# Projection of p among the moment products, and the last gate columns as two groups of 256

**Trace summary.** The page is one execution under the profiler, slowest core; times in us unless marked ns, Lnnn a source line. Parts: engine busy times, 40 slices in busy tenths (PEclk is TensorE's granted clock), DMA queues, the critical chain, the costliest instruction groups (busy, mean ns, idle before and its releaser), DMA issues.

```text
span 846.6 us, 10257 instructions; the slowest of 8 cores (844.0 to 847.1 us)
## 1 busy us (share of the span) xinstructions
PE 819.7 (97%) x3906; PEld 672.1 (79%) x3906; DVE 524.0 (62%) x726; ACT 413.5 (49%) x588; POOL 45.6 (5%) x53
## 2 busy tenths in 40 slices
PE   8999999999999999999999999999999999999993
PEld 7787888888887888887788888888888888766771
DVE  4866656354446446775665755667777536768795
ACT  6644545242345434444545544547544244647764
POOL 1000000000000000000010110000334010000000
PEclk9999999999999999999999999999999999999997
DMA  8753363323229132553464454465662476589991
GB/s 258 262 136 108 118 152 95 125 75 100 81 94 276 48 100 99 199 173 125 152 199 139 144 188 148 139 210 188 190 219 100 162 231 233 189 262 324 333 334 51
DMA packets 39200, 143.08 MB, mean 169 GB/s; under 512 B 4528, under 2 KB 4528, under 8 KB 38768
## 3 DMA queue, kind: packets, MB, share of 16 engines
q1 hardware_dynamic: 37008, 133.22, 48.6%
q0 software_dynamic: 2144, 9.21, 3.9%
HBM read 141.36 MB, written 1.05 MB: 168 GB/s over the span
## 4 chain that ended last, share of the span: by engine, by line
PE 77%; DVE 9%; ACT 6%; DMA 4%; issue 3%; SPq 0%; ACTq 0%; DVEq 0%
PE acc L621 15%; PE acc L623 14%; PE acc L622 14%; PE own L621 7%; PE own L623 7%; PE own L622 7%; DVE w_lo L1190 3%; ACT w_hi L945 3%; DMA raw<-in_slabs 2%; DMA arena<-in_slabs 2%; PE tr L830 1%; PE tr L729 1%; PE st L739 1%; DVE u_lo L1197 1%; DVE u_lo L1190 1%
## 5 line engine op out<-in xcount | busy, mean ns | idle before, releaser
L1190 DVE TENSOR_TENSOR w_lo<-raw,w_hi 128x1024 fp32r<-128x1024 f32 x133 | 163.6, 1239 | 114.3 <-ACT w_hi L945 113.6
L621 PE MATMUL acc<-u_hi,w_lo 128*128 128x512 f32 x536 | 211.5, 395 | 5.2 <-ACT w_hi L945 2.0
L623 PE MATMUL acc<-u_hi,w_hi 128*128 128x512 f32 x536 | 208.8, 390 | 0.0
L622 PE MATMUL acc<-u_lo,w_hi 128*128 128x512 f32 x536 | 208.7, 389 | 0.0
L945 ACT CAST w_hi<-raw 128x1024 fp32r<-128x1024 f32 x133 | 138.3, 1046 | 74.5 <-PE acc L623 40.8
L621 PEld LDWEIGHTS acc<-u_hi,w_lo 128*128 128x128 f32 x536 | 100.6, 188 | 29.5 <-issue 6.0
L623 PEld LDWEIGHTS acc<-u_hi,w_hi 128*128 128x128 f32 x536 | 100.6, 188 | 21.2
L622 PEld LDWEIGHTS acc<-u_lo,w_hi 128*128 128x128 f32 x536 | 100.7, 188 | 20.8 <-issue 0.7
L1190 DVE TENSOR_TENSOR w_lo<-arena,w_hi 128x1024 fp32r<-128x1024 f32 x59 | 72.7, 1238 | 26.8 <-ACT w_hi L945 26.4
L621 PE MATMUL own<-u_hi,w_lo 128*128 128x512 f32 x192 | 75.8, 395 | 0.0
L623 PE MATMUL own<-u_hi,w_hi 128*128 128x512 f32 x192 | 74.8, 390 | 0.0
(11 more groups left out here) (269 smaller groups left out, 1174.2 us busy)
## 6 DMA issues: line engine op xcount, KB each, us to landing
raw<-in_slabs SPq DMA_DIRECT2D x148, 512.0 KB, 4.7
arena<-in_slabs SPq DMA_DIRECT2D x72, 512.0 KB, 5.7
raw<-in_x_feat SPq DMA_DIRECT2D x12, 512.0 KB, 7.1
arena<-in_x_tok POOLq DMA_DIRECT2D x8, 512.0 KB, 8.8
arena<-in_x_moment SPq DMA_DIRECT2D x8, 512.0 KB, 5.2
raw<-in_x_moment SPq DMA_DIRECT2D x8, 512.0 KB, 4.9
arena<-in_x_feat SPq DMA_DIRECT2D x4, 512.0 KB, 8.4
arena<-in_rows POOLq DMA_DIRECT2D x2, 1024.0 KB, 11.4
```

Of the source, the lines that this page charges most:

```text
L621: mm(ps, s_lo, m_hi, start=start, stop=False)
L622: mm(ps, s_hi, m_lo, start=False, stop=False)
L623: return mm(ps, s_hi, m_hi, start=False, stop=stop)
L1190: v.tensor_tensor(lo, raw_for(w), hi.bitcast(F32), ALU.subtract).then_inc(lo_done, 1)
```

**Old kernel.**

| | us |
|---|---|
| time, median of 3 executions | 957.87 (850.21 to 965.45) |
| the profiled execution, its own time | 849.45 |
| its span, core 3 (the slowest) | 847.1 |
| spans of the 8 cores | 844.0 to 847.1 |
| TensorE busy, share of the span | 97% |
| VectorE busy | 62% |
| ScalarE busy | 49% |

**Task.**

```python
h = x                                        # (1, 1024, 2048) f32
u = rms_norm(h, norm_mix_w)
proj = u @ w_in                              # q, f, i, z of 8 HGRN2 heads; q, k, v, z of 4 GLA heads
...
o_h = chunk_gated_linear_attention(...)      # 8 heads, state 128x128
o_g = chunk_gated_linear_attention(...)      # 4 heads, dk 128, dv 256
y = concatenate([y_h, y_g]) @ w_out          # 2048 x 2048
h = h + y
e = rms_norm(p @ ple_proj, ple_norm_w)       # p: (1024, 256), ple_proj: 256 x 2048
gate = sigmoid(rms_norm(h, ple_gate_norm_w) @ ple_gate_w + ple_gate_b)   # 2048 x 2048
h = h + gate * e
out = rms_norm(h, final_norm_w)
```

**Patch.** The four pieces of the projection of p ("E") move from between O and T into the moment rounds 12 to 15, one behind each round, with banks of their own (the two that O takes later); p is loaded and split earlier, the parts lie in buffers of their own, and the squares of e and its row factor move among the first pieces of O. The last group of 512 gate columns is computed as two groups of 256: its first four pieces finish columns 1,536 to 1,791 over all rows, the last four finish columns 1,792 to 2,047 in another bank. Each of the two goes through the gate steps by itself. In the last group the steps of the groups before stand ahead of the splits of the pieces. The sum of squares of all but the last 256 columns is taken beforehand, the last Newton step has three instructions instead of four, and of the last scalings three are on VectorE and one on ScalarE, which stores its own columns. Cut to its core:

```diff
+
+def fin_piece(c):
+
+    return ("T", 3, c, 1) if c < NGRP - 1 else ("T", 1 if c == NGRP - 1 else 3, NGRP - 1, 1)
+
+
+def fin_cols(c):
+
+    return slice(c * G, (c + 1) * G) if c < NGRP - 1 else slice((NGRP - 1) * G + (c - NGRP + 1) * G // 2, (NGRP - 1) * G + (c - NGRP + 2) * G // 2)
+
+
+def last_rows(q, j):
+
+    return [4 * kq + 2 * j + kk for kq in (q % 2, q % 2 + 2) for kk in range(2)]

...
         order += {0: [("state", 1, NH - 1), ("dg", 0), ("dg", 1), ("bB", 6)], 1: [("bC", 6), ("lvP", 1), ("lvA", 0)],
-                  9: [("qb",)], 10: [("oh",)], 11: [("osq", 0)], 12: [("onorm", 0)], 13: [("oy", 0)]}.get(f, [])
+                  9: [("qb",)], 10: [("oh",)], 11: [("psplit",), ("osq", 0)], 12: [("onorm", 0)], 13: [("oy", 0)]}.get(f, [])
         if 2 <= f < 2 + LEVELS:
...
             order.append(("lvB", f - 2))
+        if f >= KT - NGRP:
+            piece(("E", f - KT + NGRP))
+            order.append(("ecopy", f - KT + NGRP))
         for j in ([] if f < 2 else [(f - 2) // 2] if f % 2 == 0 else [KT // 2 - 2, KT // 2 - 1] if f == KT - 1 else []):
...
-    steps = {0: [("osq", 1)], 1: [("onorm", 1)], 3: [("psplit",)], 4: [("oy", 1)],
+    steps = {0: [("osq", 1)], 1: [("onorm", 1)], 4: [("oy", 1)],
+             5: [("esq", 0), ("esq", 1)], 6: [("esq", 2), ("esq", 3)], 7: [("erms",)],
              8: [("ytr", 2), ("ytrF", 2)], 9: [("ytrH", 2)], 10: [("ytr", 3), ("ytrF", 3), ("ytrL", 2)], 11: [("ytrH", 3)],
              12: [("ytrL", 3)]}
     at = 0
@@ -213,27 +232,24 @@
             if g and kq >= 2:
                 order += {(2, 0): [("hadd", g - 1)] + ([("htrL", g - 2)] if g > 1 else []), (2, 1): [("hsq", g - 1)],
                           (3, 0): [("htr", g - 1), ("htrF", g - 1)], (3, 1): [("htrH", g - 1)]}[kq, j]
-    for g in range(NGRP):
-        piece(("E", g))
-        order.append(("ecopy", g))
-        order += {0: [("hadd", 3), ("htrL", 2)], 1: [("hsq", 3)], 2: [("htr", 3), ("htrF", 3)], 3: [("htrH", 3)]}[g]
-    steps = {0: [("htrL", 3)], 2: [("hrms",)], 3: [("esq", 0)], 4: [("esq", 1)], 5: [("esq", 2)], 6: [("esq", 3)],
-             8: [("erms",)], 9: [("escale", 0)], 14: [("escale", 1)], 17: [("escale", 2)], 22: [("escale", 3)]}
+    steps = {0: [("hadd", 3), ("htrL", 2)], 1: [("hsq", 3), ("htr", 3), ("htrF", 3)], 2: [("htrH", 3)], 3: [("htrL", 3)],
+             4: [("hrms",)], 9: [("escale", 0)], 14: [("escale", 1)], 17: [("escale", 2)], 22: [("escale", 3)]}
     at = 0
     for g in range(NGRP):
         for kq in range(4):
             for j in range(2):
+                if g == NGRP - 1:
+                    order += {0: [("finS", 2), ("finW", 1)], 1: [("finB", 2), ("finC", 2)], 2: [("finQ", 2)], 4: [("finZ", 3), ("finS", 3)],
+                              5: [("finB", 3), ("finC", 3)], 6: [("finQ", 3), ("finW", 2)]}.get(at % 8, [])
                 piece(("T", kq, g, j))
                 order += steps.get(at, [])
-                if g:
-                    order += [[], [("finS", g - 1)], [], [("finB", g - 1)], [("finE", g - 1)], [],
-                              [("finC", g - 1)], [("finQ", g - 1)]][at % 8]
-                if g > 1 and at % 8 == 2:
-                    order.append(("finW", g - 2))
+                if 0 < g < NGRP - 1:
+                    order += {1: [("finS", g - 1)], 3: [("finB", g - 1)], 4: [("finC", g - 1)], 6: [("finQ", g - 1)]}.get(at % 8, [])
+                    if g > 1 and at % 8 == 2:
+                        order.append(("finW", g - 2))
                 at += 1
-        order.append(("finZ", g))
-    order += [("finS", NGRP - 1), ("finW", NGRP - 2)] + [(step, NGRP - 1) for step in ("finB", "finE", "finC", "finQ")]
-    order += [("end",)]
+        order.append(("finZ", g if g < NGRP - 1 else NGRP))
+    order += [("finS", NGRP), ("finW", NGRP - 1), ("finB", NGRP), ("fsum",), ("finC", NGRP), ("finQ", NGRP), ("end",)]
...
+        p_t = unit(14)[:, 0:PLE]
+        p_hi_at, p_lo_at = glr_all[:, 0:PLE], glr_all[:, PLE:2 * PLE]
+        e_tok = [run[:, 0:G], unit(9), unit(39), unit(31)]
...
+        e_ps = [st_ps, misc]
...
+        def fin_part(bufs, c):
+
+            return bufs[c % 2] if c < NGRP - 1 else bufs[c % 2][:, 0:G // 2]
+
+        def fin_bank(c):
+
+            return co[c][:, :] if c < NGRP - 1 else (co[NGRP - 1] if c == NGRP - 1 else own_ps[0])[:, 0:G // 2]
...
+            def last_group(w, q, j):
+
+                ps = fin_bank(NGRP - 1 + q // 2)
+                for n, k in enumerate(last_rows(q, j)):
+                    if w in WHOLE:
+                        r = whole_row(k)
+                        ins = mm(ps, h_whole[:, r * P:r * P + P], raw_at(RAW_NO["w", w])[:, n * 256:n * 256 + 256],
+                                 start=False, stop=k == KT - 1)
+                    else:
+                        ins = passes(ps, u_hi[:, k, H_COLS], u_lo[:, k, H_COLS], *weights(w, n * 256, n * 256 + 256), k == 0, False)
+                return ins
...
                     if g == 0:
                         pe.wait_ge(p_hi, 1)
                         pe.wait_ge(p_lo, 1)
-                        pe.wait_ge(y_ready, 2)
+                        pe.wait_ge(state_added, PASSES * NH)
+                        kg_here(pe)
                     if g >= 2:
                         pe.wait_ge(e_copied, g - 1)
                     wait_piece(w)
                     for k in range(2):
-                        last = passes(own_ps[g % 2][:, :], u_hi[:, k, P_COLS], u_lo[:, k, P_COLS], *weights(w, k * G, k * G + G),
+                        last = passes(e_ps[g % 2][:, :], p_hi_at[:, k * P:k * P + P], p_lo_at[:, k * P:k * P + P], *weights(w, k * G, k * G + G),
                                       k == 0, k == 1)
                     last.then_inc(piece_done, 1)
...
+                    if g == NGRP - 1:
+                        if kq == 2 and j == 0:
+                            pe.wait_ge(e_copied, NGRP)
+                        last = last_group(w, kq, j)
                     last.then_inc(piece_done, 1)
...
-                    act.wait_ge(t_w, NGRP)
-                    for g in (1, 3):
-                        cols = slice(g * G, (g + 1) * G)
-                        A(h_tok[:, cols], h_tok[:, cols], ACT.Copy, scale=r_f).then_inc(out_ready[1], 1)
+                    act.wait_ge(t_w, 2)
+                    cols = slice(G, 2 * G)
+                    A(h_tok[:, cols], h_tok[:, cols], ACT.Copy, scale=r_f).then_inc(out_scaled, 1)
+                    act.wait_ge(out_scaled, 1)
+                    nc.scalar.dma_start(out[:, cols], h_tok[:, cols]).then_inc(out_stored, 16)
...
+                elif kind == "fsum":
+                    vec_e.wait_ge(f_four, 1)
+                    chain(v.reduce_sum(n_sum, f_ss[:, 0:NGRP], axis=mybir.AxisListType.X))
+                    chain(v.tensor_scalar(f_part, n_sum, 1.0 / D, EPS, ALU.mult, ALU.add))
                 elif kind == "finW":
                     times_final(e[1])
                 elif kind == "end":
+                    times_final(NGRP)
                     vec_e.wait_ge(t_sq, 1)
-                    mean_square(f_ss)
-                    times_final(NGRP - 1)
-                    row_factor(3, r_f).then_inc(rf_ready, 1)
+                    v.tensor_scalar(n_var, f_ss[:, NGRP:NGRP + 1], 1.0 / D, f_part, ALU.mult, ALU.add).then_inc(nvar_ready, 1)
+                    vec_e.wait_ge(nvar_ready, 3)
+                    vec_e.wait_ge(ny_ready, 3)
+                    chain(v.scalar_tensor_tensor(out=n_tmp, in0=r_f, scalar=n_var, in1=r_f, op0=ALU.mult, op1=ALU.mult))
+                    chain(v.tensor_scalar(n_tmp, n_tmp, -0.5, 1.5, ALU.mult, ALU.add))
+                    v.tensor_tensor(r_f, r_f, n_tmp, ALU.mult).then_inc(rf_ready, 1)
                     vec_e.wait_ge(rf_ready, 1)
-                    vec_e.wait_ge(t_w, NGRP)
-                    for g in (0, 2):
+                    vec_e.wait_ge(t_w, NGRP + 1)
+                    for g in (0, 2, 3):
                         cols = slice(g * G, (g + 1) * G)
-                        v.tensor_scalar(h_tok[:, cols], h_tok[:, cols], r_f, None, ALU.mult).then_inc(out_ready[0], 1)
+                        v.tensor_scalar(h_tok[:, cols], h_tok[:, cols], r_f, None, ALU.mult).then_inc(out_ready, 1)
...
```

More of the change, by code:

```diff
@@ L336, in build @@
         o_ss, o_var, o_r, o_tmp = (small[:, 16 + 12 * q:28 + 12 * q] for q in range(4))
-        h_ss, e_ss, f_ss = small[:, 64:68], small[:, 68:72], small[:, 72:76]
+        h_ss, e_ss, f_ss, f_part = small[:, 64:68], small[:, 68:72], small[:, 102:107], small[:, 107:108]
         r_h, r_e, r_f = small[:, 76:77], small[:, 77:78], small[:, 78:79]
@@ L368, in build @@
         h_tok = unit(19, 4)
-        p_t = unit(31)[:, 0:PLE]
-        e_tok = unit(4, 4)
+        p_t = unit(14)[:, 0:PLE]
+        p_hi_at, p_lo_at = glr_all[:, 0:PLE], glr_all[:, PLE:2 * PLE]
+        e_tok = [run[:, 0:G], unit(9), unit(39), unit(31)]
         plew, gateb = unit(10, 4), unit(32, 4)
@@ L374, in build @@
         t_tmp = [unit(17), unit(18)]
```

(89 more changed lines are left out.)

**Outcome.** Change in run time: +0.71%.

The changed kernel takes 855.85 us (median of 5) where the kernel before takes 850.21: the ratio is 1.0071, with a 95% interval of 1.0058 to 1.0084, so it is 6 us slower. The profiled execution of the changed kernel took 856.46 us; its slowest core is core 5, with a span of 854.7 us.

A forecast was written before the change was run, and what follows sets the result against it. It took the 13.50 us chain behind TensorE's last matmul, overlapped by nothing, as the larger part to gain from. From 849.45 us, 0.5 + 2.2 + 0.4 + 0.2 - 0.5, near 2.8 us, gave 846.8 us, range 843 to 852.

The forecast's parts named there:

- The projection of p costs in its new place what it cost in the old, and a wait of 0.5 us for an eviction goes: Last moment rounds: TensorE already fully busy, so the four pieces cost the same; the old place's 0.5 us bank wait disappears.
- Passes of 256 columns cost like half a pass of 512: Gate products: twice as many passes of 256 columns cost about what those of 512 do, at most a few tenths more.
- The nine steps behind the last matmul get shorter by 2.2 us: Behind TensorE's last matmul: halved columns save 0.22 us on five ScalarE steps and 0.28 on four VectorE steps.
- The Newton step: End chain: an addition replaces the mean square's reduction, and the final weight's multiplication leaves the Newton step's way; 0.4 us saved.
- the store from another queue: At the kernel's end, after the last scalings: storing from another queue saves 0.2 us.
- The steps of the third group and of the first 256 columns crowd VectorE at the end and hand 0.5 us to it: Last 12 us of VectorE: the third group and first half of the last crowd it, possibly costing the end 0.5 us.
- The way to the other side that was named: Around the moved projection: late p, evictions binding splits and unfilled transposes idle TensorE three to six us, giving 852 us.

**Why the prediction was wrong.**

The forecast was 846.8 us, some 3 us faster (its sum of 2.8 us off 849.45 gives 846.65); the changed kernel took 855.85 us, 6 us slower than before. **The main cause** is the order in the last group of gate columns: the gate steps of earlier groups stand ahead of the splits of the last pieces of weights. (In a split, ScalarE rounds a piece to its high part and VectorE subtracts to get the low part; TensorE needs both.) The gate steps pass from VectorE to ScalarE and back, and whichever engine is not at work on them waits instead of splitting. TensorE then waits for splits, 5.1 us in the last group on the slowest core (0.5, 0.8, 1.9 and 2.0 us at four of its pieces), and the group's stage takes 20.6 us in the mean of the cores instead of 14.0. With this order alone put into the kernel before, with no other part of the change, the stage took 21.1 us and the time was 858 us, where the kernel before took 852.7 in the middle of its executions on the same chip. With the steps of the last group moved behind the splits in the changed kernel, the stage fell to 15.2 us and the time to 1.0027 of before (1.0013 to 1.0042); with the steps of the second and third group put back as well, the stage was 14.0 us, and the time 1.0012 of before (0.9999 to 1.0025).

Point by point:

- **The projection of p costs in its new place what it cost in the old, and a wait of 0.5 us for an eviction goes: right so far, but no gain came of it.** The stretch of the last moment rounds became longer by 5.46 us in the mean of the cores, and the one from the output projection to the gate product shorter by 4.68 us only; the predicted gain of 0.5 us is a loss of 0.8 us (of 0.2 us beside the kernel with the order alone, where the projection also stands in its old place). The four pieces had filled the time ahead of the last transposes of the residual: there TensorE waited on no core before, and now it waits for VectorE's addition on all, 0.4 to 2.0 us and 1.2 in the mean. Less the 0.5 us that went, this is a loss of 0.7 us; that it is the whole difference was not tried. With the move alone, the kernel's time was 0.9994 of before (0.9967 to 1.0022).
- **Passes of 256 columns cost like half a pass of 512: right.** They start 0.12 us apart at full clock, those of 512 columns 0.23, and with the gate steps behind the splits the last group took 13.96 us in two groups of 256, where it took 14.03 in one of 512.
- **The nine steps behind the last matmul get shorter by 2.2 us: right for the steps, but half of the cores do not get all of it.** A step on 128x256 takes 419 ns on ScalarE and 427 on VectorE, where those on 128x512 took 630 and 692. From the last matmul to the sum of squares it was 6.4 us before, and 4.4 after on the four cores where TensorE's clock had fallen. On the four where it stayed at 1.00 it was 5.0: there TensorE ends earlier, and the first step starts 0.7 us after it, behind the chain of the first 256 columns. The Newton step saved 0.2 us, not 0.4, and the store from another queue 0.1 us, not 0.2 (6.1 us from the scaling to the end before, 6.0 after). In the mean of the cores the whole stretch fell from 14.17 to 12.20 us.
- **The steps of the third group and of the first 256 columns crowd VectorE at the end and hand 0.5 us to it: this is the step that failed,** in size and in place. The prediction looked at VectorE alone, took the 0.5 us from no row, and looked for the cost at the end of the chain. It is not busy time that costs, it is the order: in the last group of the changed kernel VectorE is busy 13.4 of 20.4 us and ScalarE 10.6, and still TensorE waits for both. The cost was 6.6 us of TensorE's time, thirteen times the term, and more than all gains. The order stands in the diff: the gate steps are added to the list ahead of the call of piece(), which first adds a split.
- **The way to the other side that was named, a late load of p and the lost filling of the last transposes, 852 us: not the one that came.** The lost filling is there, with the 1.2 us above, but the kernel with the move alone was not slower. The slower time came by the order, and the loss was larger.

Why the order costs is seen in the kernel before, which had no room for it. On its slowest core the last two splits were ready at 828.66 and 829.80 us, and the pieces that needed them started at 828.80 and 830.27, so 0.1 and 0.5 us were to spare; on the other seven cores TensorE already waited 0.2 us for a split in this group.

```profile
827.43 1.23 DVE L1190 TENSOR_TENSOR u_lo<-raw,u_hi 128x1024 fp32r<-128x1024 f32 x1
828.58 1.22 DVE L1190 TENSOR_TENSOR w_lo<-raw,w_hi 128x1024 fp32r<-128x1024 f32 x1
```

```profile
828.80 0.48 PE L621 MATMUL acc<-u_hi,u_lo 128*128 128x512 f32 x1
...
830.27 0.39 PE L621 MATMUL acc<-w_hi,u_lo 128*128 128x512 f32 x1
```

In the changed kernel ScalarE's split at 831.65 us stands behind a softplus that could not start before 829.78 and the last one, at 835.11, behind an exponential that waited 1.89 us for VectorE, while the data of both pieces had been there since 828. Each engine took its steps in the order of its list. The Trainium skill says so in "PSUM — Partial Sum Buffer", section "Engine vs sequencer instructions": "ScalarE/VectorE/GpSimdE queues are strict FIFO." The trace agrees: in neither of these idle times, 1.96 us ahead of the softplus and 1.89 us ahead of the exponential, did ScalarE take the split that stood behind the waiting step.

A smaller part of the loss is the granted clock of TensorE. On the slowest core it fell at 835.3 us, 1.2 us after the end of the gap of 1.85 us, and was at half, the lower of its two levels (1.2 instead of 2.4 GHz), from 836 to 842 us; the passes of 256 columns started 0.21 us apart instead of 0.12. In the changed kernel the stage took 21.1 to 22.1 us on the four cores where the clock fell and 19.7 on the four where it stayed at 1.00. With idle matmuls in both gaps the clock stayed at 1.00 on all, and the stage took 19.7 us in the mean; the time of that kernel, 1.0051 of before (1.0032 to 1.0071), is not told apart from that of the changed one, 1.0071 (1.0058 to 1.0084).

The new order also had a use, which is why undoing it does not give the forecast: with the steps behind the splits, the stretch behind the last matmul grew from 12.2 to 15.3 us, since on core 2 the last 256 columns' first step then started 2.9 us after the last matmul, behind the chains of the other groups. With the steps among the second and third group's pieces put back too, the end still took 15.1 us, against 14.2 before. So the 2 us that the shorter chain of the last 256 columns saves are lost behind the splits, where the extra chain of the first 256 stands in its way; ahead of the splits they stay, and TensorE loses more. An order that gains was not looked for.

The sizes of the steps could be read off before: for f32 operands of two tensors, the Trainium skill in "VectorE: DVE Perf Modes", section "The TRN2 errata — SBUF-src ops pay a fixed extra latency per instruction", gives (N+151)/0.96 ns, by which an estimate for 256 columns is 424 ns and for 512 columns 691; the traces agree with 426 and 692 for finC. By the traces, the fixed part of such a step is 0.16 us (twice 426 ns at 256 columns less 692 at 512), which is why halving the columns took only 0.27 us off a step, and why a second chain of half size costs more than half of the first.

**What to carry to other kernels.**

Where two engines prepare the operands of a third, their place in the list can be worth more than their busy time: before a chain that goes back and forth between them is put ahead of the work that feeds the third, count for each step the wait for the other engine, and compare the sum with the lead of the prepared work. Here that lead was 0.1 to 0.5 us and the order cost 6.6 us. Splitting the last group shortens the last chain but adds a chain of its own; with the added chain behind the splits it gained nothing here.

**What was not expected of the hardware.**

After waits of about 2 us in the last group the granted clock of TensorE fell to half on some cores and not on others of the same execution. It was 0.50 in the window from 830 to 834 us on core 1, from 834 to 838 on core 2, from 836 to 842 on core 5 and from 838 to 840 on core 0; on cores 3, 4, 6 and 7 it was 1.00 until the last matmul, though TensorE's waits in stage d were as long there (4.8 us in sum on each of the four, 3.8 to 5.1 on the others). It fell with passes of 512 columns too: with the order alone in the kernel before, passes on core 2 that had started 0.23 us apart started 0.43 us apart from 833 us to the end.
